# One unit of queries and C per feature tile of a reordered front, and group 0's X and B projected between the units of z

### What does this kernel compute?

```python
def layer(x, c, pos, conv_ctx, h0, kv_ctx, ffn_ctx, p):
    mod = jax.nn.silu(c) @ p['w_ada'] + p['b_ada']
    sh1, sc1, g1, sh2, sc2, g2 = jnp.split(mod[:, None, :], 6, axis=-1)
    hn = rmsnorm(x, p['norm_mix_pre']) * (1 + sc1) + sh1
    proj = hn @ p['w_in']
    z, xbc, dt, q, k, v, gates = jnp.split(proj, IN_SPLITS, axis=-1)
    y_ssm, conv_new, h_new = ssm_branch(z, xbc, dt, conv_ctx, h0, p)
    ...
    g_ssm, g_att = jnp.split(jax.nn.sigmoid(gates), 2, axis=-1)
    merged = g_ssm * (y_ssm @ p['w_ssm_out']) + g_att * (y_att @ p['w_att_out'])
    x = x + g1 * rmsnorm(merged @ p['w_out'], p['norm_mix_post'])
    hn = rmsnorm(x, p['norm_ffn_pre']) * (1 + sc2) + sh2
    gate, up = jnp.split(hn @ p['w_ffn_in'], 2, axis=-1)
    gate, ffn_new = causal_dwconv(gate, ffn_ctx, p['ffn_conv_w'], p['ffn_conv_b'])
    f = (jax.nn.silu(gate) * up) @ p['w_ffn_out']
    x = x + g2 * rmsnorm(f, p['norm_ffn_post'])
    return x, (h_new, conv_new, k_new, v_new, ffn_new)
```

### Which lines change?

The front now projects keys and values and one unit of queries and C for each feature tile, so an `o` piece is streamed for each tile. Group 0's X and B weights leave the `f` pieces (which shrink to keys and values) and come as `w` pieces like those of the other groups; their 24 steps of three matmuls are spread, four at a time, behind the first six units of z. Keys and values move to banks 5 to 7, group 0's X and B to banks 0 to 2, and the turns, the time steps and the decay sums to banks 3 and 4. At the start x comes in four transfers instead of two, the small early constants are issued by ACT's queue and hold the identity; the sum of squares, its root and the reciprocal are taken per token (128x5 values) and then spread over the partitions by five matmuls, instead of being taken on the spread 128x576 tile. 12 and 2 matmuls without a use are put into the start, and 7 instead of 9 stand ahead of the channel mixer, where the Sqrt table is now loaded behind the gates' Tanh instead of at the root of the o rows.

```diff
-STREAM = [("a", 0), ("f", 0), ("a", 1), ("a", 2), ("f", 1), ("a", 3), ("a", 4), ("f", 2), ("a", 5), ("a", 6), ("f", 3), ("a", 7)]
-STREAM += [("o", n) for n in range(QC_O, Z_O + 6)] + [("w", n) for n in range(2)] + [("o", n) for n in range(Z_O + 6, GATE_O)]
+STREAM = [("a", 0), ("f", 0), ("a", 1), ("o", 0)]
+for _t in range(1, KB):
+    STREAM += [("a", _t + 1)] if _t + 1 < KB else []
+    STREAM += [("f", (_t + 1) // 2)] if _t % 2 == 1 and _t + 1 < KB else []
+    STREAM += [("o", _t)]
+STREAM += [("o", Z_O), ("w", 0), ("o", Z_O + 1), ("o", Z_O + 2), ("o", Z_O + 3), ("w", 1)]
+STREAM += [("o", n) for n in range(Z_O + 4, Z_O + 7)] + [("w", n) for n in (2, 3)] + [("o", Z_O + 7)]
 for _G in range(GROUPS - 1):
     if _G + 2 < GROUPS:
-        STREAM += [("w", 2 * (_G + 1) + n) for n in range(2)]
+        STREAM += [("w", 2 * (_G + 2) + n) for n in range(2)]
     STREAM += [("ada", n) for n in ada_of(_G)]
 STREAM += [("o", n) for n in range(GATE_O, O_UNITS)]
 PLACE = {piece: m for m, piece in enumerate(STREAM)}
 
+
+IDLE, FIRST_IDLE = 12, 2
+BRIDGE, BRIDGE_W = 7, 256
...
-                sp.dma_start(early[:], i["early"]).then_inc(in_early, 16)
-                for n in range(2):
-                    sp.dma_start(x_win[:, 4 * n:4 * n + 4], i["x"][:, 4 * n:4 * n + 4]).then_inc(in_x[n], 16)
+                for n in range(KB // 2):
+                    sp.dma_start(x_win[:, 2 * n:2 * n + 2], i["x"][:, 2 * n:2 * n + 2]).then_inc(in_x[n], 16)
                 for m in range(PLACE["o", GATE_O + 3] + SLOTS):
                     load_piece(sp, m)
                     if STREAM[m] == ("a", 0):
                         sp.dma_start(col_mask[:], i["col_mask"]).then_inc(in_mask, 16)
-                    if STREAM[m] == ("f", 1):
+                    if STREAM[m] == ("a", 7):
                         sp.dma_start(consts[:], i["consts"]).then_inc(in_const, 16)
-                    if STREAM[m] == ("f", 2):
+                    if STREAM[m] == ("o", KB - 1):
                         sp.wait_ge(const_set, 2)
+                        sp.wait_ge(turned, 1)
+                        sp.wait_ge(a_used, 2)
...
+                act.dma_start(early[:], i["early"]).then_inc(in_early, 16)
                 act.wait_ge(in_early, 16)
                 act.activation(c_th[:], c_in, ACT.Tanh, scale=0.5).then_inc(c_tanh, 1)
                 act.wait_ge(const_set, 4)
                 act.activation(rs[:, GROUPS + 3:GROUPS + 4], eps_c[:], ACT.Sqrt)
                 for t in range(KB):
-                    act.wait_ge(in_x[t // 4], 16)
+                    act.wait_ge(in_x[t // 2], 16)
                     if t >= 2:
                         act.wait_ge(sq_added, max(t - 2, 1))
                     act.activation(sq[t % 2][:], x_win[:, t, :], ACT.Square).then_inc(squared, 1)
                 act.wait_ge(sq_summed, 1)
-                act.activation(rstd[:].rearrange("p (a b) -> p a b", a=2), psum[:, 0:2, 0:COLS // 2], ACT.Sqrt, bias=eps_c[:],
-                               scale=1.0 / D).then_inc(rooted, 1)
...
-                copy_rows(1)
                 high(0)
-                for t in range(KB - 1):
-                    if t + 2 < KB:
-                        copy_rows(t + 2)
-                    shift(t + 1)
-                    split_hi(act, t + 1)
-                    high(t + 1)
-
+                act.wait_ge(first_scaled, 1)
+                act.activation(rstd[:], spread_roots, ACT.Copy).then_inc(rstd_kept, 1)
+                for t in range(1, KB):
+                    copy_rows(t)
+                    split_hi(act, t)
+                    shift(t)
+                    high(t)
+
+                act.wait_ge(w_used, KB)
+                for n in range(KT):
+                    act.activation(k_sb[:, n, :], psum[:, 5 + n, :], ACT.Copy).then_inc(kv_read, 1)
                 act.wait_ge(in_const, 16)
                 act.activation(ident_r[:], ident, ACT.Copy)
                 act.activation(after_r[:], mask_gt, ACT.Copy)
+                act.wait_ge(dt_done, 1)
+                act.activation(dt_rows, psum[:, 4, :], ACT.Copy).then_inc(dt_read, 1)
+                act.wait_ge(own_used, Z_O)
+                act.wait_ge(zeroed, 3)
+                for bank_, dst, rest in ((0, q_sb[:, 0:512], 0), (2, c_tok[:, 0:512], 2)):
+                    act.activation(dst, psum[:, bank_, :], ACT.Copy).then_inc(qc_act, 1)
+                    act.activation(c_tok[OQ * (rest + 1):OQ * (rest + 2), 512:], psum[0:OQ, bank_, :], ACT.Copy).then_inc(qc_act, 1)
+                split_hi(act, G_S)
+                split_hi(act, G_S + 1)
+                act.activation(a_exp[:], heads[:, 1, :], ACT.Exp).then_inc(a_ready, 1)
...
+                act.activation(rs[:, GROUPS + 3:GROUPS + 4], eps_c[:], ACT.Sqrt)
...
                     dve.wait_ge(gain_ready, t + 1)
-                    link(dve, dve.scalar_tensor_tensor(out=x_win[:, t, :], in0=x_win[:, t, :], scalar=gain1[:, t:t + 1],
-                                                       in1=rstd[:], op0=ALU.mult, op1=ALU.mult))
+                    if t == 0:
+                        dve.wait_ge(root_spread, 1)
+                    else:
+                        dve.wait_ge(rstd_kept, 1)
+                    ins = dve.scalar_tensor_tensor(out=x_win[:, t, :], in0=x_win[:, t, :], scalar=gain1[:, t:t + 1],
+                                                   in1=spread_roots if t == 0 else rstd[:], op0=ALU.mult, op1=ALU.mult)
+                    if t == 0:
+                        ins.then_inc(first_scaled, 1)
+                        dve.wait_ge(first_scaled, 1)
...
-                link(dve, dve.reciprocal(rstd[:], rstd[:]))
-                gain(0)
-                moved(0)
-                split_lo(dve, 0)
-                low(0)
-                gain(1)
-                for t in range(KB - 1):
-                    moved(t + 1)
-                    split_lo(dve, t + 1)
-                    low(t + 1)
-                    if t + 2 < KB:
-                        gain(t + 2)
+                dve.reciprocal(tok_root[:], tok_root[:]).then_inc(root_ready, 1)
+                for t in range(KB):
+                    gain(t)
+                    moved(t)
+                    split_lo(dve, t)
+                    low(t)
...
+                dve.wait_ge(own_used, Z_O)
+                dve.wait_ge(zeroed, 3)
+                dve.tensor_copy(q_sb[:, 512:], psum[:, 1, :]).then_inc(qc_dve, 1)
+                dve.tensor_copy(c_tok[2 * OQ:3 * OQ, 512:], psum[0:OQ, 1, :]).then_inc(qc_dve, 1)
                 for n in range(KT):
                     dve.wait_ge(kv_read, n + 1)
                     at = [rot[:, n, ROT * j:ROT * (j + 1)].unsqueeze(1).to_broadcast((P, KV, ROT)) for j in range(2)]
                     rotate(k_sb[:, n, 0:KV * HD].rearrange("p (h d) -> p h d", d=HD), KV, at[0], at[1],
                            ("p (h d) -> p h d", dict(d=ROT)))
-                convolve(0, X0)
+                split_lo(dve, G_S)
...
+                def key_tile(n):
+                    return slice(KEY0 + P * n, KEY0 + P * (n + 1))
+
+                def high_keys(t):
+                    pe.wait_ge(h_hi, t + 1)
+                    wh = w_hi[t % SPLITS][:, 0:KV_W]
+                    for n in range(KT):
+                        pe.matmul(psum[:, 5 + n, :], hp_hi[:, t, key_tile(n)], wh, start=t == 0, stop=False)
+
+                def low_keys(t):
                     pe.wait_ge(h_lo, t + 1)
                     pe.wait_ge(w_lo_done, t + 1)
                     wh, wl = w_hi[t % SPLITS][:, 0:KV_W], w_lo[t % SPLITS][:, 0:KV_W]
                     for n in range(KT):
-                        c = slice(KEY0 + P * n, KEY0 + P * (n + 1))
-                        pe.matmul(psum[:, n, :], hp_hi[:, t, c], wh, start=t == 0, stop=False)
-                        pe.matmul(psum[:, n, :], hp_lo[:, t, c], wh, start=False, stop=False)
-                        mm = pe.matmul(psum[:, n, :], hp_hi[:, t, c], wl, start=False, stop=t == KB - 1)
-                    if t == KB - 1:
-                        mm.then_inc(kv_done, 1)
-
-                def first_group(t):
-                    for q in range(3):
-                        c = slice(KV_W + P * q, KV_W + P * (q + 1))
-                        wh, wl = w_hi[t % SPLITS][:, c], w_lo[t % SPLITS][:, c]
-                        pe.matmul(psum[:, 5 + q, :], wh, hp_hi[:, t, 0:WIN], start=t == 0, stop=False)
-                        pe.matmul(psum[:, 5 + q, :], wh, hp_lo[:, t, 0:WIN], start=False, stop=False)
-                        mm = pe.matmul(psum[:, 5 + q, :], wl, hp_hi[:, t, 0:WIN], start=False, stop=t == KB - 1)
+                        pe.matmul(psum[:, 5 + n, :], hp_lo[:, t, key_tile(n)], wh, start=False, stop=False)
+                        mm = pe.matmul(psum[:, 5 + n, :], hp_hi[:, t, key_tile(n)], wl, start=False, stop=t == KB - 1)
                     mm.then_inc(w_used, 1)
 
+                def first_group(steps):
+
+                    for n in steps:
```

(199 more changed lines are left out.)

66 lines of the change are left out of this document (35 added, 31 removed).

### What does the profiler show before the change?

One profiled execution on the slowest core, in us unless ns is written; L12 is line 12 of the kernel. 1 busy time (PEld: TensorE's weight loads), 2 busy tenths in 40 slices (PEclk: granted clock), 3 DMA queues, 4 the chain that ended last, 5 costly groups with the idle time before them and its releaser, 6 DMA issues.

```text
span 495.8 us, 9680 instructions; the slowest of 8 cores (494.2 to 495.8 us)
## 1 busy us (share of the span) xinstructions
PE 465.0 (94%) x4050; PEld 282.9 (57%) x4050; DVE 265.1 (53%) x535; ACT 197.7 (40%) x413; POOL 41.7 (8%) x54
## 2 busy tenths in 40 slices
PE   0488999999999999999999999999999999999994
PEld 0256783343868687777778775435655733334562
DVE  0665557617787778686878866323202501245323
ACT  4343465335564554545454535025021411223221
POOL 1011111100102020111111111000000000000000
PEclk9979999999999999999999999999999999999998
DMA  7999998999915444453628284999999999999940
GB/s 207 321 334 328 337 340 295 309 307 320 325 29 130 166 136 178 131 188 111 209 86 275 87 264 140 307 338 327 343 338 340 305 337 343 309 343 330 334 176 28
DMA packets 21451, 124.62 MB, mean 251 GB/s; under 512 B 2808, under 2 KB 5240, under 8 KB 8608
## 3 DMA queue, kind: packets, MB, share of 16 engines
q1 hardware_dynamic: 21408, 124.00, 76.7%
HBM read 122.28 MB, written 1.71 MB: 250 GB/s over the span
## 4 chain that ended last, share of the span: by engine, by line
PE 86%; DMA 5%; SPq 5%; DVE 2%; ACT 1%; issue 0%; DVEq 0%; ACTq 0%
PE psum L404 38%; PE psum L393 8%; PE psum L395 8%; PE psum L394 8%; DMA raw_w<-in_a 5%; PE psum L1447 3%; PE psum L1480 3%; PE psum L1463 2%; SPq L337 2%; SPq L477 2%; PE psum L1489 1%; PE psum L1499 1%; PE psum L1658 1%; PE psum L1507 1%; PE psum L1496 1%; PE psum L1516 1%
## 5 line engine op out<-in xcount | busy, mean ns | idle before, releaser
L393 PE MATMUL psum<-hp_hi,w_hi 128*128 128x512 f32 x168 | 66.7, 397 | 0.0
L395 PE MATMUL psum<-hp_hi,w_lo 128*128 128x512 f32 x168 | 65.5, 390 | 0.0
L394 PE MATMUL psum<-hp_lo,w_hi 128*128 128x512 f32 x168 | 65.5, 390 | 0.0
L964 DVE SCALAR_TENSOR_TENSOR cv<-raw_c,consts,cv 128x512 f32<-128x512 f32 x72 | 62.3, 865 | 2.6
L404 PE MATMUL psum<-raw_w,own 128*32 128x512 f32 x480 | 53.5, 594 | 0.0
L404 PE MATMUL psum<-raw_w,hn 128*32 128x512 f32 (+1 forms) x384 | 39.8, 567 | 0.0
L393 PEld LDWEIGHTS psum<-hp_hi,w_hi 128*128 128x128 f32 x168 | 31.6, 188 | 6.7 <-issue 0.8
L395 PEld LDWEIGHTS psum<-hp_hi,w_lo 128*128 128x128 f32 x168 | 31.5, 188 | 6.7
L394 PEld LDWEIGHTS psum<-hp_lo,w_hi 128*128 128x128 f32 x168 | 31.6, 188 | 5.9
L375 DVE TENSOR_TENSOR w_lo<-raw_w,w_hi 128x1024 fp32r<-128x1024 f32 (+1 forms) x29 | 34.3, 1185 | 0.1
L404 PEld LDWEIGHTS psum<-raw_w,own 128*32 128x32 f32 x480 | 14.7, 110 | 31.7 <-issue 31.4
(11 more groups left out here) (275 smaller groups left out, 769.2 us busy)
## 6 DMA issues: line engine op xcount, KB each, us to landing
raw_w<-in_o SPq DMA_DIRECT2D x51, 1024.0 KB, 17.9
raw_w<-in_ada SPq DMA_DIRECT2D x16, 1024.0 KB, 10.4
raw_more<-in_o SPq DMA_DIRECT2D x16, 1024.0 KB, 20.4
raw_w<-in_a SPq DMA_DIRECT2D x8, 1024.0 KB, 22.5
raw_w<-in_w SPq DMA_DIRECT2D x7, 1024.0 KB, 5.6
raw_w<-in_f SPq DMA_DIRECT2D x4, 896.0 KB, 22.2
raw_w<-in_w SPq DMA_DIRECT2D x7, 512.0 KB, 6.7
raw_more<-in_o SPq DMA_DIRECT2D x4, 768.0 KB, 18.6
```

Source lines behind the costliest of these rows:

```text
L393: pe.matmul(bank(p), wh, hp_hi[:, k, 0:WIN], start=k == 0, stop=False)
L394: pe.matmul(bank(p), wh, hp_lo[:, k, 0:WIN], start=False, stop=False)
L395: mm = pe.matmul(bank(p), wl, hp_hi[:, k, 0:WIN], start=False, stop=k == KB - 1)
L964: ins = dve.scalar_tensor_tensor(out=out, in0=raw[:, k:k + WIN], scalar=cpar[:, t, k:k + 1], in1=out, op0=ALU.mult, op1=ALU.add)
```

### What were the times without the change?

| | before |
| --- | --- |
| time, median of 3 runs | 497.54 us (496.98 to 497.65) |
| time of the profiled execution | 497.61 us |
| its span, slowest core (all cores) | 495.8 us (494.2 to 495.8) |
| PE busy | 465.0 us, 94% |
| DVE busy | 265.1 us, 53% |
| ACT busy | 197.7 us, 40% |
| chain that ended last | PE 86%, DMA 5%, SP's queue 5%, DVE 2%, ACT 1% |
| read from HBM | 122.28 MB, 250 GB/s over the span |

### What happened to the run time?

Slower: a run takes 1.9% more time than it did.

| | before | changed |
| --- | --- | --- |
| time, median | 497.54 us (10 runs) | 506.93 us (9 runs) |
| time of the profiled execution | 497.61 us | 505.77 us |
| its span, slowest core (all cores) | 495.8 us (494.2 to 495.8) | 504.0 us (502.5 to 504.0) |
| PE busy | 465.0 us, 94% | 486.2 us, 96% |

The ratio to the kernel before is 1.0189, 95% interval 1.0178 to 1.0200: the change makes the kernel slower, by 9.4 us. The forecast was 496.4 us, range 494.0 to 499.2. In a second measurement, on another chip, the ratio was 1.0165 (1.015 to 1.018), 504.93 against 496.71 us.

A forecast was written before the change was run, and what follows sets the result against it. PE was taken to bound the kernel, with the front turning DMA-bound: 497.5 us before, plus 0.2 for the loop's start, less 1.3 for the table load, about 496.4 us, range 494.0 to 499.2.

The forecast's parts named there:

- PE bounds the kernel: Whole kernel: from 124.20 us PE runs nearly without a gap, so the loop's start and the mixer wait set the gain.
- the front becomes DMA-bound at 7.2 us for a tile: Front: each tile streams 2.36 MB, 7.2 us at 326 to 334 GB/s, against about 6 us of PE.
- queries and C end near 75 us: Front: 22.2 MB stand up to the last q/C piece, so q/C ends near 75 us.
- group 0 starts near 84 us: Front: first z unit near 81 us, then group 0 after two splits of the weights; loop starts near 124.4 us.
- 40.4 had been added up: Group 0's start to the loop's: z units 18.7, 72 matmuls 16.8, turns about 4.6, matmul-kind switches some 0.3 us.
- the other side: Between z units: turns wait for DVE and ACT, loop starts 3 us later, time 499.3 us; chance of slower 0.28.
- the table load leaves the chain, 1.28 us: Ahead of the mixer: the 1.28 us table load, loaded early, goes; two fewer filler matmuls keep the bridge shorter.
- more frequent switches between plain and fp32r matmuls: Between group 0's start and the loop's: more switches between matmul kinds cost some 0.3 us.

### Why was the prediction wrong?

The main cause of the 9.4 us: the reordered front makes PE wait twice where it had not waited, and its clock falls behind both waits (in the profiled execution on six of eight cores behind the first and on all eight behind the second). On core 7 it waits 2.2 us at 84 us, because group 0's first X weights now arrive behind the first piece of z and must be split before use, and 2.5 us at 134 us, because VectorE's work for C and group 0, up to the z rows that the loop's first turn reads, now ends after z. Half clock behind the waits costs 1.6 us each time. Those are 2.2 + 1.6 + 2.5 + 1.6 = 7.9 us of core 7's 8.95 us up to the loop's second turn. With both waits attacked, by streaming and using the first weights ahead of the last unit of queries and C, and by turning C one unit of z earlier, the time fell from 504.93 to 498.97 us, 6.0 of the 8.2 us that the change cost on that chip (496.71 before). With nothing moved and matmuls without a use put into both gaps, no core lost its clock in the profiled execution: group 0's first four steps, behind the first gap, took 2.9 us instead of 4.5, and the loop's first round, behind the second, 26.1 instead of 27.7.

**That PE bounds the kernel, so that the change is worth what it moves the loop's start.** Half right. Behind the loop's second turn little moved: from there to the turn ahead of the mixer it was 0.6 us shorter (1.0 us gained just ahead of the mixer, 0.4 us lost on the way, which was not traced), from there to the end equal within 0.05 us. But the loop's start was the wrong mark. It came 4.6 us late (128.79 against 124.17 us), and 4.3 us more were lost in the first round behind it.

**That the front becomes DMA-bound at 7.2 us for a tile.** Wrong for the tiles, right for the pieces behind them. The units of queries and C started at 37.72, 44.02 and 50.35 us, 6.3 us apart, which is PE's own work, and PE waited for DMA 0.9 us at one unit (70.23 us) and 0.3 us at the first of z. The transfers did run without a pause (share 0.99 to 1.01 from 20 to 80 us); by the first unit of queries and C at 31.44 us they had brought about 8.9 MB, an estimate from 252 and 335 GB/s, where about 6.4 MB were needed, and that lead of 2.5 MB covered the difference until 70 us. The forecast had queries and C end near 75 us; they ended at 77.8, since the first tile's keys began only at 26.78 us and the clock stood at 0.50 from 20 to 28 us. The total to that point came out near because one error offset the other.

**That group 0 starts near 84 us and then runs at full speed.** This step failed first. It started at 86.02 us, since its weights came at 83.51 us and the two splits took until 85.87, and it started cold: four steps took 4.51 us on that core and 2.91 us on a core that kept its clock. VectorE was itself at the rotation of the keys until 84.57 us, so earlier weights alone, without their split ahead of that work, would have gained little; the kernel with earlier weights moved both. A term for a clock that falls in a wait was missing in the sum. From group 0's start to the loop's it took 42.8 us where 40.4 had been added up: 1.6 us are that clock, 0.8 us lie spread over units, steps and turns. Behind this wait core 7's granted clock was 0.56 and 0.59 of full speed in two stretches of 2 us. The Trainium skill, "TensorE: Matmul & The Clock Gate", section "HAM oscillation — how this bites in real kernels", tells of this: a wait for DMA lets the engine drop its clock, and the next tile starts cold. The trace agrees on six of the eight cores, though this wait was for the split of weights that DMA had just brought; the other two kept the full clock.

**That the other side would be VectorE's and ScalarE's work between the units of z, 3 us at the loop's start.** The mechanism was named and the price undersized, and it was left out of the sum; the time given for it, 499.3 us, lies just above the stated range. No turn between the units of z waited. It showed one step later than said: the loop's first projection needs none of that work and began without a wait; the turn behind it needs the z rows (2.53 us of wait), and the clock that fell there cost 1.6 us more, 27.7 us instead of 26.1 from first to second turn. With matmuls without a use in that gap the 26.1 came back. VectorE was not short of time in the front: it stood idle for 4.83 us up to 120.08 us, waiting for C. The backlog comes from where C's turn stands in PE's order: it came at 115.69 us, where before it had come at 108.69. Turned one unit earlier, it left 0.6 us of the wait. The price of this step was 2.64 + 1.69 = 4.3 us on core 7, where 3 us were named, and it came on top of the 4.62 us by which the loop started late.

**That the table load leaves the chain, 1.28 us.** Right in kind, 0.3 us too large. ScalarE's root no longer waits for its table, but for VectorE, which had been hidden behind the load. The chain of waits of the changed kernel has it (start us, us, what):

```profile
398.61 0.33 DVE mix L1233
...
399.04 0.30 ACT rs L844
```

From the last turn of mix to the turn ahead of the mixer it took 12.94 us before (381.95 to 394.89) and 11.98 now (391.26 to 403.24), 0.96 less. The Trainium skill, "ScalarE: Activation LUTs", section "What ACT_TABLE_LOAD costs", gives about 1283 ns for the load and a further drain of 1380 ns for each switch of tables; the load of 1.28 us in the kernel before agrees, but there it began 0.02 us behind the instruction before it and the root followed it 0.01 us later, and 0.96 us were gained, so this chain shows no drain.

**What is left open.** With both moves, C turned earlier and the first weights earlier, the kernel is still 2.26 us slower than before. Its loop starts at 123.7 to 125.1 us against 122.7 to 124.2, and the first turn still waits 0.6 us. A wait of 1.38 us for ScalarE's read of the bank with queries and C, which the earlier weights uncovered, is in the first number. The part of the more frequent switches between plain and fp32r matmuls, put at 0.3 us in the forecast, was not measured by itself, nor was the move of the splits apart from that of the weights. The time of the kernel with matmuls in both gaps was not measured on a chip where all cores kept their clock. The front before could not be put back alone, as its order of pieces and PE's order hang together.

### What carries over to other kernels?

When work is moved between stages of a PE-bound kernel, follow not only PE's sum but the last producer of each step behind the move: here ScalarE and VectorE had enough time in total, and PE still waited, since the transfer that fed them stood late and the turn that fed them stood late. Add to each new wait what the clock may lose behind it; here gaps of 2.2 and 2.5 us cost another 1.6 us each. And judge a fix by the slowest core: turning C one unit earlier gained 3.3 us on the median core and 1.7 us of time; with the late weights mended as well the time was 6.0 us shorter.

### What did the runs show of the hardware?

The length of a wait did not tell whether the clock would fall at once. In one execution of the changed kernel core 4 waited 1.75 us and its next matmuls were at half clock (0.63 us each instead of 0.39), while core 0 waited 1.93 us and core 2 2.48 us, and both kept full clock. At the second gap, of 2.5 us, all eight cores fell in that execution; in a later one of the same kernel one core of eight did not, with 26.09 us to its second turn where the others took 27.6 to 27.7. With the first weights earlier, behind the same wait of 2.5 us, three of eight cores in one execution and five of eight in another did not lose it within that round. Matmuls without a use in the gap, up to 0.4 us before the turn, kept it on all eight. The matmuls without a use at the very start did not keep the clock: on core 7 they ran from 1.91 to 15.36 us, PE then waited 1.93 us for the squares, and the clock was 0.50 from 20 to 28 us. The changed kernel thus varies by 1.6 us a core and a gap, and its time took values from 505.8 to 507.8 us where the kernel before stayed within 0.8 us.
